# Mixture-of-experts layer: two 192-row experts' 128-row blocks in three reduced-precision passes, weight ring of 12 half pieces in place of 18

### What is the reference?

```python
def expert_block(args):                      # float32 throughout
    xblk, e = args
    hid = jax.nn.silu(xblk @ w1[e]) * (xblk @ w3[e])     # 1024 -> 512, twice
    return hid @ w2[e]                                   # 512 -> 1024
yb = lax.map(expert_block, (xb, block_expert))
...
out = jnp.zeros((t + 1, d), y.dtype).at[slot_tok].add(y)[:t]
```

### Which lines change?

The wide experts' 128-row blocks (`shared`) become split as well. Since their raw pieces are needed again by the 64-row block, their low halves go into four buffers of their own (`wlo`), and the high halves get six buffers in place of four. The room for both is taken from the ring, which has 12 slots in place of 18.

```diff
-    RAW_AT = (128, 136, 144, 152, 96, 104, 112, 120, 0, 8, 16, 24, 48, 56, 64, 72, 176, 184)
-    HIGH_AT = (32, 40, 160, 168)
+    RAW_AT = (128, 136, 144, 152, 96, 104, 112, 120, 0, 8, 16, 24)
+    HIGH_AT = (32, 40, 160, 168, 176, 184)
+    LOW_AT = (48, 56, 64, 72)
+    NLOW = len(LOW_AT)
...
-    split = [i > 0 and rows == P and sum(b[3] == w for b in plan) == 1 for i, (_, _, rows, w) in enumerate(plan)]
+    split = [i > 0 and rows == P for i, (_, _, rows, _) in enumerate(plan)]
+    shared = [sum(b[3] == w for b in plan) > 1 for _, _, _, w in plan]
...
+    def low_of(i, part):
+
+        return wlo[low_no[i, part] % NLOW] if shared[i] else raw_lo[piece_no[i, part] % NRAW]
...
-                return whi[n % NHIGH], raw_lo[piece_no[i, part] % NRAW]
+                return whi[n % NHIGH], low_of(i, part)
...
-                    if RAW_AT[n] == 48:
-                        sp.wait_ge(h_out, 16 * NT)
-                        full(sp, ("h2T", NT - 1, 1))
-                        sp.wait_ge(nf.scaled, NT)
-                    if RAW_AT[n] == 176:
-                        sp.wait_ge(sel_used, 2)
...
+                        elif HIGH_AT[to] == 176:
+                            act.wait_ge(sel_used, 2)
...
-                    tt(raw_lo[piece][:], raw[piece][:], whi[to % NHIGH][:].bitcast(F32), ALU.subtract)\
+                    if shared[i] and low_no[i, part] >= NLOW:
+                        user, what = low_user[low_no[i, part] - NLOW]
+                        dve.wait_ge({"up_a": up_a_done, "up_b": up_b_done, "down": down_done}[what], user + 1)
+                    tt(low_of(i, part)[:], raw[piece][:], whi[to % NHIGH][:].bitcast(F32), ALU.subtract)\
```

More of the change, by code:

```diff
@@ L262, in hymba_layer @@
     whi = [sb(f"whi{i}", at_kb, [P, HALF, F], F32R) for i, at_kb in enumerate(HIGH_AT)]
+    wlo = [sb(f"wlo{i}", at_kb, [P, HALF, F], F32R) for i, at_kb in enumerate(LOW_AT)]
     xg = [sb(f"xg{i}", 80 + 4 * i, [P, D]) for i in range(2)]
@@ L483, in hymba_layer @@
                for j, part in enumerate(step_parts[steps[n][1]])}
+    low_no = {key: n for n, key in enumerate(key for key in high_no if sum(b[3] == key[0] for b in plan) > 1)}
     parted_behind = {step: [] for step in steps}
@@ L489, in hymba_layer @@
     WHI0 = 4 + 4 * KD
+    low_user = [(w, "down" if part in DOWN else "up_a" if part in UP_L[:2] else "up_b") for w, part in low_no]
+    def low_of(i, part):
+        return wlo[low_no[i, part] % NLOW] if shared[i] else raw_lo[piece_no[i, part] % NRAW]
     split_no = {i: n for n, i in enumerate(i for i in range(NP_) if split[i])}
```

### What did one profiled run look like?

How to read it: one execution, slowest core, us unless ns; L and a number is a source line. 1 busy time by engine, 2 the same in 40 slices (tenths; PEclk the granted TensorE clock), 3 DMA queues, 4 the chain that set the end, 5 groups by cost and what they waited for, 6 DMA issues and landing times.

```text
span 1417.6 us, 14872 instructions
## 1 busy us (share of the span) xinstructions
PE 1261.1 (89%) x5499; PEld 841.7 (59%) x5499; DVE 735.1 (52%) x988; ACT 477.1 (34%) x649; POOL 393.0 (28%) x489
## 2 busy tenths in 40 slices
PE   4999988999789998999996389999899989999980
PEld 4444447768578765888885356666545655456530
DVE  5699999738432133243444735665305644046503
ACT  3210021335332253244322125545215543145313
POOL 6087878999000000000000002222113211132110
PEclk8999997899899999999998589999999999999995
DMA  9100410332240130001005857999999999899956
GB/s 307 40 1 0 148 60 1 104 104 90 89 168 1 60 135 0 30 31 58 32 31 219 330 193 288 353 384 393 405 382 375 389 399 401 334 379 401 397 203 255
DMA packets 68234, 282.37 MB, mean 199 GB/s; under 512 B 12320, under 2 KB 20592, under 8 KB 43584
## 3 DMA queue, kind: packets, MB, share of 16 engines
q1 hardware_dynamic: 56256, 259.82, 47.0%
q0 software_dynamic: 8384, 17.21, 5.0%
q10 hardware_dynamic: 3520, 4.36, 0.8%
HBM read 260.91 MB, written 29.88 MB: 205 GB/s over the span
## 4 chain that ended last, share of the span: by engine, by line
PE 72%; DMA 10%; SPq 6%; DVE 5%; ACT 3%; issue 3%; POOL 0%; ACTq 0%; POOLq 0%; DVEq 0%
PE bank L690 10%; PE bank L691 10%; PE bank L692 10%; DMA raw<-moe_w 7%; PE bank L560 6%; SPq L1077 6%; PE bank L914 5%; PE bank L514 4%; PE bank L943 4%; PE bank L646 4%; PE bank L570 4%; PE bank L907 3%; PE bank L734 2%; PE bank L770 2%; PE bank L590 1%
## 5 line engine op out<-in xcount | busy, mean ns | idle before, releaser
L1698 DVE TENSOR_TENSOR raw_lo<-raw,whi 128x2048 fp32r<-128x2048 f32 x78 | 176.2, 2287 | 99.7 <-ACT whi L1636 99.5
L1296 POOL DMA_INDIRECT h_rows<-yb,rows_of_block x34 | 60.1, 1768 | 425.9 <-ACT yb L1616 425.9
L1695 DVE SCALAR_TENSOR_TENSOR yT<-conv_in,taps,yT 128x1024 f32<-128x1024 f32 x120 | 165.6, 1380 | 4.4
L1636 ACT ACTIVATE whi<-raw 128x2048 fp32r<-128x2048 f32 x78 | 144.7, 1906 | 29.2 <-DMA raw<-moe_w 29.2
L914 PE MATMUL bank<-raw,xw 128*64 128x512 f32 x576 | 130.8, 596 | 0.0
L560 PE MATMUL bank<-xT,slab 128*128 128x512 f32 x256 | 112.4, 602 | 2.2 <-ACTq L1389 2.2
L1695 DVE SCALAR_TENSOR_TENSOR hid<-hid,gate_of_row,bank 64x512 f32<-64x512 f32 (+1 forms) x34 | 25.1, 739 | 150.5 <-PE bank L692 60.6
L1270 POOL MEMSET upper<- 128x128 f32 x1 | 0.2, 205 | 342.1 <-PE bank L692 342.1
L1615 ACT ACTIVATE yb<-bank 64x512 f32<-64x512 f32 (+1 forms) x34 | 20.2, 594 | 212.9 <-PE bank L943 147.4
L1290 POOL DMA_INDIRECT xg<-xn_rows,rows_of_block x34 | 64.8, 1905 | 97.1 <-DVE rows_of_block L1692 66.3
L690 PE MATMUL bank<-whi,xw_hi 128*128 128x512 f32 x208 | 84.3, 405 | 6.6 <-issue 6.6
(11 more groups left out here) (331 smaller groups left out, 2543.8 us busy)
## 6 DMA issues: line engine op xcount, KB each, us to landing
raw<-moe_w SPq DMA_DIRECT2D x192, 1024.0 KB, 24.3
h<-x SPq DMA_DIRECT2D x16, 512.0 KB, 6.8
slab<-w_in SPq DMA_DIRECT2D x3, 2048.0 KB, 14.2
slab<-xk_w SPq DMA_DIRECT2D x2, 2048.0 KB, 10.3
slab<-xv_w SPq DMA_DIRECT2D x2, 2048.0 KB, 9.9
slab<-w_out SPq DMA_DIRECT2D x2, 2048.0 KB, 8.7
w_rows<-xq_w SPq DMA_DIRECT2D x8, 512.0 KB, 3.5
h_rows<-h SPq DMA_DIRECT2D x8, 512.0 KB, 2.8
```

The source lines that it names most:

```text
L1636: nc.scalar.activation(whi[to % NHIGH][:], raw[piece % NRAW][:], ACT.Copy)\
L1695: return V.scalar_tensor_tensor(out=out, in0=a, scalar=s, in1=b, op0=op0, op1=op1)
L1698: return V.tensor_tensor(out, a, b, op)
```

### How long did it take before?

| | |
|---|---|
| time, median of 3 (lowest to highest) | 1421.18 us (1416.4 to 1421.39) |
| profiled execution: its time, its span | 1419.33 us, 1417.6 us |
| busy share of PE / DVE / ACT / POOL | 89% / 52% / 34% / 28% |
| chain that ended last, by engine | PE 72%, DMA 10%, SPq 6%, DVE 5%, ACT 3% |
| loads `raw<-moe_w` | 192 of 1 MB, 24.3 us from issue to landing |
| experts, first product to last | about 817 to 1375 us |
| DMA share, the page's 13 slices from 886 to 1347 us | 9 tenths or more in 12, 8 tenths in one |

### What happened to the run time?

Slower: a run takes 1.7% more time than it did.

| | before | after |
|---|---|---|
| time, median | 1420.28 us | 1441.55 us (1440.12 to 1447.66) |
| ratio | | 1.0169, 95% interval 1.0147 to 1.0191 |
| profiled execution: time, span | 1419.33 us, 1417.6 us | 1440.12 us, 1438.3 us |

The change makes the kernel 1.7% slower, 21 us. Of the page of the kernel after: the busy times and shares; the chain that ended last by engine and by line; the weight loads with their time to landing.

The account below looks back on a forecast made before the run. Weight loads and TensorE, nearly in balance, set the end in turn. Three lead losses of 16 us less 8.6 us for shorter products gave +39 us on 1421: 1459 us predicted, 1438 to 1479 in 8 of 10 cases.

Parts of the forecast that it names:

- 48 us for three times six slots of lead: At the start and both wide experts, six pieces of load lead are lost, 16 us each; nothing absorbs it.
- The lead at the start: Before the first wide expert: the ring of 12 fills before the first block ends, so the lead is 16 us smaller.
- I count 16 us again, for each of the two: At each wide expert six of 12 slots are held until its second block is done, costing 16 us.
- the 23 to 25 us by which a load starts later there: At a wide expert a piece waits for the second block's down half, not its first up half; lead hid some.
- The 8.6 us that three passes in place of fp32 take off: In the wide experts' 128-row blocks, three passes replace four, saving 4.3 us per block, 8.6 us in all.
- The way to the other side: If twelve slots keep queues full, only 8.6 us and some low-half waits remain, about 1410 us; faster by over 0.5%: 0.06.
- fits into idle time: At the wide experts, ACT's and DVE's rounding of their twelve pieces was claimed to fit into idle time.

### Why was the prediction right in direction and range, and which of its terms were off?

The prediction was 1459 us, slower by 39 (48 us for three times six slots of lead, less 8.6 for the shorter products; on its 1421 us that makes 1460); measured were 1441.55 us, slower by 21, in a stage in which weight loads and TensorE set the end in turn. The main cause is as it said: the ring of 12 slots, in place of 18, lets the loads run less far ahead. With the ring cut to 12 and nothing else changed the kernel took 1453.53 us, 35.7 us over before.

**The lead at the start, "6 x 2.65 = 16 us smaller": right.** With the ring cut alone, the stretch from the fifth block to the first wide expert grew by 15.3 us, from 131.3 to 146.6, at a full share of the queues (1.01) in both. At its start the queues had brought 33.1 MB in place of 39.4, six half pieces less.

**"I count 16 us again, for each of the two" wide experts: too large, and this is the failed step.** With the ring cut alone, 10.4 and 11.1 us were measured in the stretches behind them. The step took six slots for six half pieces of lead. But the lead that a wide expert can give is also bounded by how much the queues can bring while TensorE works on it: 13.3 MB in 34.9 us with 18 slots, 9.0 MB with 12. The difference is 4.3 MB, four half pieces and not six, 11 us at 392 GB/s. By the end of the second wide expert the difference since 740 us is 4.0 MB, again four, 11 us at the 360 GB/s of the stretch behind it. At the first wide expert SyncE did wait for a slot of the ring of 18 (12.3 us at the longest), but the loads already issued kept the queues busy (share 0.99), so the full ring cost next to nothing there; with 16 slots the share is still 0.95. With the ring cut to 16 slots alone the kernel took 1421.75 us, 0.35% more than before, where 12 slots cost 2.6%: here the cost per slot rises steeply as the ring shrinks. The prediction had said that the lead hides a part of the 23 to 25 us by which a load starts later there, but did not work out how large that part is.

**The 8.6 us that three passes in place of fp32 take off: the size was right, that it may be subtracted in full was luck.** (The rows of its first up half, 6.87 against 5.6 us, give 3.9 us a block when taken three times, and it counted 4.3; the windows bear out the larger one.) The two wide experts' stages are shorter by 4.2 and 4.1 us in the changed kernel, and the whole stage is shorter than with the ring of 12 alone by 7.4 us in one profile and 9.8 in another. But with the ring kept at 18, and the low halves left out for want of room, the three passes left the time where it was, 1418.55 us, ratio 0.9999 (0.9982 to 1.0016): the stages were 8.3 us shorter together, and the stretches behind them 7.1 us longer. There the loads do not pause for long, and in the stretches behind their pace sets the end. With 12 slots they do pause at each wide expert, until TensorE has finished with its weights, and this pause shrinks with TensorE's work: from the shares 0.72 and 0.66 over 34.9 us the queues idle about 10.3 and 12.3 us with the ring alone, from 0.79 and 0.71 over 30.7 and 30.8 us about 6.9 and 9.4 us with the three passes (idle time worked out as the stretch times one minus share over 1.02). So by the windows the gain is real only since the ring had been made short. The way to the other side, about 1410 us if twelve slots keep the queues full, fell with its condition, as they do not; and its number was wrong too, as even 18 slots with three passes took 1418.55 us.

**Not foreseen: about 5 us less ahead of the experts.** The code there is the same, and yet both profiles of the changed kernel are 5.1 and 5.8 us earlier in the attention stage; see the last section. It makes part of the gap between 39 and 21.

**That the rounding "fits into idle time": nothing contradicts it.** The wide experts' stages took 30.7 and 30.8 us in the changed kernel, and 30.8 and 30.7 where VectorE's part of the rounding was left out. With two high buffers fewer the stage of the experts took 586.5 us against 588.6 and 586.2. With the same room used for two more ring slots the kernel took 1428.96 us, 13 us less than the changed kernel.

In sum, predicted 48 - 8.6 = 39; by the traces 36.2 (the ring alone, 559.8 to 596.0 us) - 7.4 (three passes at 12 slots) = 28.8 in the stage, and 8.1 less outside it, 20.7. Of the 8.1, 5.1 are the earlier arrival in the attention stage. The measured time lies 3.6 us inside the lower end of the stated range (1438 to 1479): the ring was put 11.8 us too high and the 8.1 us were not foreseen, both in the same direction. Shown by runs: that the ring is the cause, that TensorE's shorter work alone gains nothing at 18 slots, and that six high buffers in place of four bring nothing. Argued from windows only: that the pause at the wide experts is what carries the three passes' gain. Not tried: a ring longer than 18, and 18 slots together with the low halves.

One view misleads here. In the kernel before PE is busy for 34.90 of 34.90 us in both wide experts, and taking 4 us of this work away from each, with 18 slots, changed the time by a ratio of 0.9999. The Trainium skill says in "Perfetto Trace Analysis", section "Identifying the Most-Contended Engine", that the busy share of matmuls is not a good measure of how near a kernel is to its limit; this trace agrees, for the DMA share of 0.99 beside it told more. The same page's section "Roofline" puts the ceiling of a core that is alone at its memory at its 16 DMA engines, some 435 GB/s; this trace's rates lie below that: 386 to 393 GB/s at full share in the stretches ahead of and between the wide experts, in all five kernels whose stage was cut into windows.

### What carries over to other kernels?

Where loads and compute set the end in turn, count a buffer ring's worth in the bytes that the queues can bring during the long compute phases, and not in slots: here slots 17 and 18 gave 0.35%, and slots 13 to 16 gave 2.2%. In this kernel, cutting compute in a phase in which the loads ran ahead gained nothing, as the loads then had that much less time; where they stood still for want of a slot it gained. Before trading slots for faster arithmetic, measure the short ring alone and compare GB/s times us over the phase for both sizes.

### What else the runs showed of the hardware

The kernel after was 5.1 us earlier in the attention stage, and 6.4 us earlier at the experts' first product (810.8 against 817.2 us), with unchanged code ahead of both. Most of this arises near 240 us, where TensorE's granted clock differs: the kernel after is 1.0 us behind at 233 us and 4.4 us ahead at 253. One stretch there, kernel before and then kernel after (windows, columns as above):

```profile
242.00:246.00 4.00, 4.00 (x22) 3.33 (x24) 3.89 (x4) 0.00 (x0) 3.84 (x6) 0.50 0.00 0
```

```profile
242.00:246.00 4.00, 4.00 (x36) 3.24 (x36) 3.89 (x4) 0.50 (x1) 3.84 (x7) 0.96 0.00 0
```

In 242 to 246 us the granted clock is 0.50 before (1.2 GHz) and 0.96 after (2.4 GHz for nearly all of it), and TensorE gets through 36 records in the same 4.00 us in place of 22. Just ahead of it, in 232 to 239 us, TensorE was nearly idle: it was busy for 1.05 us in the kernel before and for 2.25 us in the kernel after. But this does not sort the runs. In the second profile of the kernel after it was busy for only 0.95 us and the clock in 242 to 246 us was 1.00; with four high buffers it was busy for 3.27 us and the clock was 0.50. What decides it stays open. In the seven profiles the product group of the attention stage starts at 748.1 to 756.9 us, with the same code ahead of it. So of two builds that differ only late in the program, one may be some microseconds faster early on, and a difference of a few microseconds between them is not to be put down to the edit until the stage that it changed has been looked at.
